# Value projection fed with x before its norm, and every load of the first stage issued at once

**Profiler page.** One profiled execution on the slowest core, in us unless ns is written; L12 is line 12 of the kernel. 1 busy time (PEld: TensorE's weight loads), 2 busy tenths in 40 slices (PEclk: granted clock), 3 DMA queues, 4 the chain that ended last, 5 costly groups with the idle time before them and its releaser, 6 DMA issues.

```text
span 772.6 us, 13907 instructions; the slowest of 8 cores (757.0 to 772.6 us)
## 1 busy us (share of the span) xinstructions
PE 728.9 (94%) x4791; PEld 381.2 (49%) x4872; DVE 426.4 (55%) x613; ACT 339.4 (44%) x486; POOL 312.1 (40%) x310
## 2 busy tenths in 40 slices
PE   3599999999999999999999999999999999999984
PEld 1143455555565445454444444476555555555542
DVE  2435525555564799997243333322465666677574
ACT  1279863333342533333211111143456556655673
POOL 1114424444433555765601110135543655565443
PEclk9799999999999999999999999999999999999997
DMA  7953708111000990100698797459920342442343
GB/s 129 260 155 110 108 2 137 28 28 28 1 1 2 133 166 14 15 14 0 188 252 218 181 228 191 132 91 158 243 43 16 109 124 97 97 120 87 110 111 136
DMA packets 57972, 82.39 MB, mean 107 GB/s; under 512 B 37680, under 2 KB 41392, under 8 KB 55856
## 3 DMA queue, kind: packets, MB, share of 16 engines
q1 hardware_dynamic: 51280, 58.60, 26.7%
q0 software_dynamic: 6624, 22.91, 18.9%
HBM read 78.97 MB, written 16.78 MB: 124 GB/s over the span
## 4 chain that ended last, share of the span: by engine, by line
PE 85%; DMA 6%; DVE 3%; issue 3%; ACT 2%; POOL 0%; DVEq 0%; SPq 0%; POOLq 0%; ACTq 0%
PE ps L1291 33%; PE ps L1353 8%; PE ps L1357 8%; PE ps L1384 7%; PE ps L1392 6%; PE ps L1266 6%; PE ps L1400 6%; PE ps L1434 3%; PE ps L1448 3%; DMA WQ<-w_q 2%; DMA XC<-xt 2%; DVE HT L952 1%; PE ps L1316 1%; DMA WV<-w_v 1%; PE ps L1303 1%
## 5 line engine op out<-in xcount | busy, mean ns | idle before, releaser
L1291 PE MATMUL ps<-HT,UGA 128*128 128x512 bf16 (+1 forms) x624 | 130.0, 359 | 0.9
L848 ACT ACTIVATE PR<-ps 128x2048 bf16<-128x2048 f32 x48 | 90.1, 1877 | 55.6 <-PE ps L1434 55.6
L1291 PEld LDWEIGHTS ps<-HT,UGA 128*128 128x128 bf16 x640 | 61.4, 98 | 54.8 <-issue 1.1
L585 POOL TENSOR_TENSOR YB<-YB,SGF 128x512 bf16<-128x512 bf16 (+1 forms) x40 | 68.1, 1721 | 49.8 <-DVE YB L1061 26.3
L562 POOL TENSOR_TENSOR M<-M,UC 128x512 f32<-128x512 f32 (+1 forms) x40 | 53.9, 1347 | 83.0 <-DVE M L1018 79.5
L1266 PE MATMUL ps<-WV,HT 128*128 128x512 bf16 x282 | 71.8, 405 | 10.4 <-DVE HT L952 5.0
L650 POOL TENSOR_TENSOR Y<-ON,SG 128x512 bf16<-128x512 f32 x28 | 37.9, 1352 | 81.4 <-DVE ON L1123 81.4
L1353 PE MATMUL ps<-WO,YA 128*128 128x512 bf16 x284 | 68.1, 381 | 0.2
L1357 PE MATMUL ps<-WO,YB 128*128 128x512 bf16 x281 | 67.8, 381 | 0.4
L1291 PE MATMUL ps<-HT,WX 128*128 128x512 bf16 (+1 forms) x314 | 65.7, 367 | 0.3
L824 ACT ACTIVATE JUNKO<-XT 128x1024 bf16<-128x1024 f32 x18 | 19.0, 1057 | 105.8 <-DVE XT L1071 105.8
(11 more groups left out here) (128 smaller groups left out, 1104.0 us busy)
## 6 DMA issues: line engine op xcount, KB each, us to landing
XT<-x_tok SPq DMA_DIRECT2D x18, 512.0 KB, 4.5
XC<-xt SPq DMA_DIRECT2D x8, 1024.0 KB, 10.7
x_kept<-XT SPq DMA_DIRECT2D x16, 512.0 KB, 5.0
XR<-x_kept SPq DMA_DIRECT2D x15, 512.0 KB, 4.2
out<-XR SPq DMA_DIRECT2D x15, 512.0 KB, 2.6
UGA<-w_uga POOLq DMA_DIRECT2D x8, 512.0 KB, 7.3
WO<-w_o POOLq DMA_DIRECT2D x8, 512.0 KB, 22.8
WV<-w_v POOLq DMA_DIRECT2D x8, 256.0 KB, 10.8
```

Source lines behind the costliest of these rows:

```text
L585: pool.e.tensor_tensor(out=y, in0=y, in1=SGF[n % 3][:, 0:w], op=ALU.mult).then_inc(yb_done, 1)
L848: act.e.activation(out=PR[i % 2][:, j, :, :].rearrange("p h q -> p (h q)"), in_=PS[:, 0:4, :].rearrange("p b n -> p (b n)"), func=AF.Exp, ...
L1291: m = pe.e.matmul(p[:, 0:size], w(kc), HT[:, kc, n0:n0 + size], start=kc == 0, stop=kc == 7)
```

**Old kernel.**

- Median of 3 runs: 767.09 us (766.98 to 768.62)
- The profiled execution: 774.29 us, span 772.6 us on its slowest core
- TensorE busy: 728.9 us, 94% of the span
- TensorE on the chain that ended last: 85% of the span
- First matmul of the next stage: 106.76 us from the start
- TensorE busy in 0 to 50 us, by tens: 1.86, 5.40, 4.19, 6.67, 9.95 us
- Granted clock in the same tens: 1.00, 1.00, 0.70, 0.67, 0.95
- ScalarE busy in 50 to 80 us, by tens: 9.28, 9.54, 9.57 us

**Task.**

```python
def rms_norm(x, g):
    return x * lax.rsqrt(jnp.mean(x * x, axis=-1, keepdims=True) + EPS) * g

h = rms_norm(x, norm_0)                      # x: (2, 8192, 1024) float32
z = h @ w_in_0                               # 1024 -> 5 * 1024
a_u, a_v, a_gate, b_x, b_gate = split(z)
v = rms_norm(gelu(a_v), a_v_norm_0)          # the first stage makes gelu(a_v)
ya = gelu(a_u) * (w_s @ v + b_s) * silu(a_gate)
yb = multiscale_pool(b_x) @ w_g * b_scale * silu(b_gate)
x = x + concat([ya, yb]) @ w_out_0
# layer 1: norm, windowed attention with gate, output projection, final norm
```

**Change tried.** The value matmuls of chunks 0 to 3 no longer wait for the norm. HT first receives x times the norm's weight (`gained`: for chunks 0 to 2 half of it on ScalarE, half on VectorE, for chunk 3 all on VectorE), and the reciprocal root, one number for each token, is the scale of the gelu. For that it is needed with tokens on partitions: `token_sums` makes it on TensorE, with a 128x128 block of squares as the weights and one column of ones as the moving side, 8 matmuls for each tile; VectorE adds EPS and GpSimd raises to -0.5. The old `sums` stay, since the next stage needs normed x: `front` writes it into HT after the last value matmul of the chunk. Chunk 4 goes the old way. Chunks 1 to 3 of x have buffers of their own, chunk 4 reuses that of chunk 0; the loads of chunks 0 to 3 and of both halves of WV are issued with no wait. The squares of the first four features' blocks of chunks 3 and 4 go to GpSimd. On TensorE, chunks 0 to 2 take the features in steps across tiles, and the order of the groups is new.

```diff
+FIRST = ([('v', 0, 0), ('v', 1, 0), ('r', 0), ('n', 0)] + [('v', t, 0) for t in range(2, 6)]
+         + [('r', 1), ('n', 1)] + [('v', t, 1) for t in range(6)] + [('v', t, 0) for t in range(6, 10)]
+         + [('r', 2), ('n', 2)] + [('v', t, 1) for t in range(6, 10)]
+         + [('v', 10, 0), ('v', 11, 0), ('r', 3), ('v', 12, 0), ('v', 13, 0), ('n', 4), ('n', 5), ('n', 3)]
+         + [('v', t, 1) for t in range(10, 14)] + [('v', t, h) for t in range(14, 18) for h in range(2)])
+FRONT = (0, 1, 4, 2, 3)
+NORM = (0, 1, 4, 2, 5, 3)
...
-    XC = [at(f"XC{i}", [128, 8, 512], F32, Z + 16384 * i) for i in range(2)]
+    XC = [at(f"XC{c}", [128, 8, w], F32, (Z, Z + 16384, 37120, 53504, Z)[c]) for c, (_, w) in enumerate(CH)]
...
     def sp_program(sp):
-        for i in range(4):
-            x_chunk(0, i, 2 * i, 2 * i + 2)
         sp.e.dma_start(out=COLS[:], in_=d_cols[:, :, :]).then_inc(c_cols, 16)
-
-        sp.wait_ge(w_v[1], 16)
-        for i in range(2):
-            x_chunk(1, i, 4 * i, 4 * i + 4)
+        x_chunk(0)
+        x_chunk(1)
+        x_chunk(2)
+        x_chunk(3)
...
-        for c in (2, 3, 4):
-            sp.wait_ge(h_done, 8 * (c - 1))
-            for i in range(2):
-                x_chunk(c, i, 4 * i, 4 * i + 4)
+        sp.wait_ge(h_done, front_n(0))
+        x_chunk(4)
...
     def pool_program(pool):
-        pool.wait_ge(x_in[0][1], 16)
...
-        pool.wait_ge(x_in[1][0], 16)
...
+        w_values(0)
+        w_values(1)
+        pool.wait_ge(mhalf_set, 1)
+        r_power(0)
+        r_power(1)
...
     def act_program(act):
+        def gained(c):
+            n0, w = CH[c]
+            act.wait_ge(c_cols, 16)
+            for kc in (2, 3, 6, 7):
+                act.wait_ge(x_in[c][kc // 4], 16)
+                act.e.activation(out=HT[:, kc, n0:n0 + w], in_=XC[c][:, kc, :], func=AF.Identity,
+                                 scale=COLS[:, 0, kc:kc + 1]).then_inc(xg_act, 1)
...
+        def gelu(t, nb):
             act.wait_ge(pe_grp, N['v', t, nb])
+            if t < 14:
+                act.wait_ge(r_rstd, t + 1)
+            act.e.activation(out=VB[:, t, nb * 512:(nb + 1) * 512], in_=bank('v', t, nb), func=AF.Gelu_apprx_tanh,
+                             scale=MS0[:, t:t + 1] if t < 14 else 1.0).then_inc(v_gelu, 1)
...
     def dve_program(dve):
+        def gained(c):
+            n0, w = CH[c]
+            dve.wait_ge(c_cols, 16)
+            for i in range(2):
+                step = 2 if c < 3 else 4
+                dve.wait_ge(x_in[c][i], 16)
+                dve.e.tensor_tensor(out=HT[:, 4 * i:4 * i + step, n0:n0 + w], in0=XC[c][:, 4 * i:4 * i + step, :],
+                                    in1=COLS[:, 0:1, 4 * i:4 * i + step].rearrange("p o k -> p k o").broadcast_to(
+                                        [128, step, w]), op=ALU.mult).then_inc(xg_dve, 1)
...
+        def r_sum(c):
+            t0, n = TILES[c][0], len(TILES[c])
+            dve.wait_ge(pe_grp, N['r', c])
+            dve.e.tensor_scalar(out=MS0[:, t0:t0 + n], in0=bank('r', c)[:, 0:n], scalar1=EPS, scalar2=None,
+                                op0=ALU.add).then_inc(r_mean, 1)
...
         def front(c):
-            dve.wait_ge(rs_done, c + 1)
+            dve.wait_ge(rs_done, NORM.index(c) + 1)
             dve.wait_ge(c_cols, 16)
+            if c < 4:
+                dve.wait_ge(pe_grp, v_last(c))
...
     def pe_program(pe):
+        def token_sums(c):
+            p = take('r', c)
+            pe.wait_ge(ones_set, 1)
+            for x in range(len(TILES[c])):
+                for kc in range(8):
+                    m = pe.e.matmul(p[:, x:x + 1], squared(c, kc)[:, x * 128:(x + 1) * 128], ONES[:, 0:1],
+                                    start=kc == 0, stop=kc == 7)
+            m.then_inc(pe_grp, 1)
...
+        p = [take('v', t, 0) for t in range(2)]
+        for k in range(0, 8, 2):
+            for t in range(2):
+                v_some(p[t], t, 0, k, k + 2)
+        token_sums(0)
+        sums(0)
+        p = [take('v', t, 0) for t in range(2, 6)]
+        for k in (0, 4):
+            for t in range(2, 6):
+                v_some(p[t - 2], t, 0, k, k + 4)
+        token_sums(1)
+        sums(1)
...
         def features(p, w, c):
             n0, size = CH[c]
+            pe.wait_ge(h_done, front_n(c))
```

More of the change, by code:

```diff
@@ L82, in r2 @@
         G.add([4 + next(ring) % 2], *name)
[L85 to L95, removed]
-    for c in (2, 3, 4):
[L97 to L101, removed]
+    for name in FIRST:
+        r8(*name)
     for b in range(8):
@@ L266, in build @@
     MS2 = at("MS2", [128, 17], F32, C0 + 1184)
-    RS = [at(f"RS{i}", [128, 512], F32, C0 + 1056 + 2048 * i) for i in range(2)]
     BBC = at("BBC", [128, 4, 128], F32, C0 + 5152)
@@ L281, in build @@
     Z = P3 + 16384
-    XC = [at(f"XC{i}", [128, 8, 512], F32, Z + 16384 * i) for i in range(2)]
+    XC = [at(f"XC{c}", [128, 8, w], F32, (Z, Z + 16384, 37120, 53504, Z)[c]) for c, (_, w) in enumerate(CH)]
+    RS = [at(f"RS{i}", [128, 512], F32, (C0 + 1056, C0 + 3104, Z + 39680)[i]) for i in range(3)]
+    RSH = at("RSH", [128, 16], F32, Z + 41728)
+    MS0 = at("MS0", [128, 14], F32, Z + 41792)
     XH = at("XH", [128, 8, 16], F32, Z + 36864)
@@ L329, in sem @@
         return nc.alloc_semaphore(name=name)
-    x_in = [[sem(f"x_in{c}_{i}") for i in range(4 if c == 0 else 2)] for c in range(5)]
+    x_in = [[sem(f"x_in{c}_{i}") for i in range(2)] for c in range(5)]
     c_xh, c_cols, c_bbc, c_edge, c_wst, c_mk, c_sink = (
@@ L357, in build @@
         sem(n) for n in ("ones_set", "eps_set", "mhalf_set", "gvh_done", "bsw_done", "esk_exp", "esk_done", "vv_ones"))
-    sq_act, sq_dve = sem("sq_act"), sem("sq_dve")
-    n_ln = sem("n_ln")
+    sq_act, sq_dve, sq_pool = sem("sq_act"), sem("sq_dve"), sem("sq_pool")
+    xg_act, xg_dve = sem("xg_act"), sem("xg_dve")
+    n_ln, n_mean, r_mean, r_rstd = sem("n_ln"), sem("n_mean"), sem("r_mean"), sem("r_rstd")
     rs_done, h_done = sem("rs_done"), sem("h_done")
@@ L378, in build @@
         sem(n) for n in ("x2_done", "x2_sum", "x2_mean", "x2_rstd", "of_done"))
[L381 removed]
+    frees = {'n': n_mean, 'r': r_mean, 'v': v_gelu, 'u': u_gelu, 'g': g_done, 's': m_done, 'x': bx_done, 'y': sgf_done,
              'o': x1_done, 'kv': vv_done, 'kr': rmul_done, 'rq': rmul_done, 'kn': kn_done,
@@ L413, in ht_n, with front_n, rs_of, v_last @@
         return 16 * (t // 2 + 1)
-    def sp_program(sp):
-        def x_chunk(c, i, k0, k1):
-            w = CH[c][1]
-            sp.e.dma_start(out=XC[c % 2][:, k0:k1, 0:w], in_=chunk_in(c)[:, k0:k1, :]).then_inc(x_in[c][i], 16)
-        for i in range(4):
-            x_chunk(0, i, 2 * i, 2 * i + 2)
+    def front_n(c):
+        return 8 * (FRONT.index(c) + 1)
+    def rs_of(c):
+        return RSH[:] if c == 5 else RS[c % 3][:, 0:CH[c][1]]
+    def v_last(c):
+        return N['v', TILES[c][-1], 1]
+    def sp_program(sp):
+        def x_chunk(c):
+            for i in range(2):
+                sp.e.dma_start(out=XC[c][:, 4 * i:4 * i + 4, :], in_=chunk_in(c)[:, 4 * i:4 * i + 4, :]).then_inc(
+                    x_in[c][i], 16)
         sp.e.dma_start(out=COLS[:], in_=d_cols[:, :, :]).then_inc(c_cols, 16)
-        sp.wait_ge(w_v[1], 16)
-        for i in range(2):
-            x_chunk(1, i, 4 * i, 4 * i + 4)
+        x_chunk(0)
+        x_chunk(1)
+        x_chunk(2)
+        x_chunk(3)
         sp.e.dma_start(out=XH[:], in_=d_xh[:, :, :]).then_inc(c_xh, 16)
@@ L522, in pool_program, with w_values, r_power, v_power @@
         pool.e.memset(MHALF[:], -0.5).then_inc(mhalf_set, 1)
-        pool.wait_ge(x_in[0][1], 16)
-        for i in range(4):
-            pool.e.dma_start(out=WV[:, 0, 2 * i:2 * i + 2, :], in_=d_wv[:, 0, 2 * i:2 * i + 2, :]).then_inc(w_v[i], 16)
-        pool.wait_ge(x_in[1][0], 16)
[L528 to L542, removed]
+        def w_values(h):
+            for i in range(4):
+                pool.e.dma_start(out=WV[:, h, 2 * i:2 * i + 2, :], in_=d_wv[:, h, 2 * i:2 * i + 2, :]).then_inc(
+                    w_v[4 * h + i], 16)
+        def r_power(t):
+            r = MS0[:, t:t + 1]
+            pool.wait_ge(r_mean, chunk_of(t) + 1)
+            pool.e.tensor_tensor(out=r, in0=r, in1=MHALF[:], op=ALU.pow).then_inc(r_rstd, 1)
+        def v_power(t):
             st = ST[:, t:t + 1]
@@ L547, in pool_program, with squares, uga @@
             pool.e.tensor_tensor(out=st, in0=st, in1=MHALF[:], op=ALU.pow).then_inc(v_rstd, 1)
+        def squares(c):
+            for i in range(2):
+                x = XC[c][:, 2 * i:2 * i + 2, :]
+                pool.wait_ge(x_in[c][0], 16)
+                pool.wait_ge(pe_grp, max(N['n', c - 2] if c < 4 else N['n', 2], N['r', c - 2]))
+                pool.e.tensor_tensor(out=SQ[c % 2][:, 2 * i:2 * i + 2, :], in0=x, in1=x,
+                                     op=ALU.mult).then_inc(sq_pool, 1)
+        w_values(0)
[3 more added lines that the diff above has]
+        r_power(1)
```

(256 more changed lines are left out.)

**Outcome.** Run time went up by 1.2%.

| | before | after |
|---|---|---|
| Median | 767.53 us (766.98 to 768.62, 4 runs) | 777.45 us (775.66 to 779.08, 4 runs) |
| Ratio to before | 1 | 1.0121 (95% interval 1.0104 to 1.0138) |
| Profiled execution, span of its slowest core | 774.29 us, 772.6 us | 775.66 us, 774.0 us |
| First matmul of the next stage, slowest of the 8 cores (timeline; the chain puts it at 106.76 before) | 106.59 us | 115.31 us |

The kernel became 1.2% slower, 9.9 us by the medians; the forecast was 762.7 us. The profiled execution of before had one die at a lower granted clock and is itself 7 us above its median, so the two spans are not compared, only the first stage: it ends 115.31 - 106.59 = 8.7 us later, nearly the whole loss.

A forecast was written before the change was run, and what follows sets the result against it. TensorE was taken as the bound, held by arrivals and its clock up to 48.5 us, then nearly always busy. Value matmuls won early, token sums and fewer stalls: 767.1 - 5.9 + 3.5 - 2 = 762.7 us, range 756.5 to 768.5.

The forecast's parts named there:

- The sum's gain of 5.9 us: First stage up to 48.5 us: 90 value matmuls done in place of 63, 27 x 0.22 = 5.9 us won.
- all of its gain before 48 us: First stage: norm off the path and queued loads win 5.9 us by 48.5 us, moving the kernel's end one for one.
- The term of 2 us for fewer later stalls: Later stalls: fewer table loads and the norm off the path save perhaps 2 us.
- A token sum costs 0.055 us: TensorE's 112 new token sums: 0.055 us each; 64 fall in the full stretch, adding 3.5 us.
- The slower way that was named: First stage: x loads delay first weights, TensorE clock low, token sums 0.1 us; about 771 us; slower by over 0.2%: chance 0.22.

**Why the prediction was wrong.**

The forecast was 762.7 us and faster; measured were 777.45 us. The main cause of the slowdown is the squares that the change moved to GpSimd, which stretch VectorE's work of the same time; the loads issued at once come second. With the squares of GpSimd done by ScalarE instead, and nothing else changed, the kernel took 770.08 us, 7.4 us less; with the waits between loads put back alone 773.1 us, 4.3 us less; with both 766.05 us, 11.4 us less and 0.24% faster than the kernel before. So the rest of the new stage is worth 0.24%.

- **The sum's gain of 5.9 us: the two load queues get equal shares of the DMA engines, so the first weights are there by 19 us, x of chunk 1 is scaled at 24, and at 48.5 us 90 value matmuls are done in place of 63.** This step failed: 65 were recorded by then, next to nothing. From 10 to 20 us both queues moved 281 packets, but x in packets of 7.3 KB and the weights in packets of 1.9 KB: 2.06 MB against 0.52 MB. The fourth piece of the first weights let TensorE go on only at 27.9 us. The other half of the step, the arrival of x, was right: forecast at about 21.5 us, landed at 21.2. But x was scaled only from 32.35 us, because VectorE's program has the norm work of chunk 0 ahead of it, and that waited for TensorE's sums behind the late weights. So chunk 1 began at 33.72 us, against 33.58 before. The share has to be worked out from the packets' sizes, and the order within each engine's program has to be followed.
- **The sum had all of its gain before 48 us come from loads that queue up.** Another order of the loads did not bring that gain either. With the waits back and the first weights in time (the fourth piece let TensorE go on at 20.6 us), the bulk of chunk 1 began at 29.33 us and not near 24, as the second half of x of chunk 1 landed only at 27.3, and TensorE then waited 2.7 us for the second half of the weights. Each order makes another load late. The old kernel's DMA engines had already been busy 93% or more in each ten microseconds from 10 to 50 us; the change raised what they moved up to 30 us from 5.49 to 6.81 MB, but most of the gain was x, which did not serve while the weights were missing.
- **The term of 2 us for fewer later stalls: it had no price for GpSimd and VectorE working side by side.** This is where most of the loss lies. Beside the GpSimd squares a VectorE square of 128x1024 took up to 2.9 us in place of 1.2, and an instruction of 0.28 us took 1.98 us; together the scaling of chunk 3, VectorE's squares of chunks 3 and 4 and those of the halo took 16.17 us in place of 9.38. Chunk 4 was scaled about 5 us too late, TensorE paused 1.38 us and three times 0.29 us, and then ran at a granted clock of 0.75 of 2.4 GHz, a mix of 1.2 and 2.4 GHz, from 100 to 110 us: 60 matmuls at 0.284 in place of 0.223 us cost 3.7 us. With two waits of 0.5 and 0.6 us for squares that is 7.1 us, about what the run without GpSimd squares gave back. That VectorE is the link was shown by leaving GpSimd its squares and giving VectorE's own to ScalarE: ratio to before 1.0067 in place of 1.0121, with chunk 4 in time and the clock up. The clock's part is read from the traces and not isolated by a run of its own. In the changed kernel and in the one with the waits back all eight cores show the long pause (1.38 to 1.42 us) and then ten microseconds at 0.66 to 0.90; in the three kernels without that pause every core stays at 1.00 from 80 to 110 us. But a pause is not the whole of it: four cores of the kernel before showed 0.88 or 0.89 from 90 to 100 us with no pause ahead.
- The Trainium skill, page "SBUF — State Buffer", section "SBUF: two separate sides", tells of a pair of ports that GpSimd shares with VectorE as an exclusive lock for the whole instruction, also against a VectorE operation with two inputs in SBUF. The trace agrees: all stretched instructions read two operands from SBUF, and the 0.28 us one ended at 85.21 us, 0.15 us behind the GpSimd square that was under way when it started. No run changed the operands alone, so the lock itself is argued and not shown.
- **A second stall stood in no term.** On every core TensorE paused 2.05 us at 55 us, until ScalarE's gelu freed a bank; on three of the eight the 32 matmuls behind it took about 1.7 us longer than on the other five. The pause stood on all eight cores of every new stage with the loads issued at once (2.04 to 2.14 us), with GpSimd's squares or without, and on none of those with the waits put back, where TensorE waited instead for the second half of the weights, until 48 us at the latest. So it goes with the loads; how much of their 4.3 us it makes, no run shows.
- **A token sum costs 0.055 us, as a 128-column matmul with a new load.** Too high: 32 of them took 0.79 us on the chain, 0.025 us each, so the 64 that the sum charged cost 1.6 us and not 3.5. This miss went the other way.
- **Put into the sum** (an estimate from the slowest cores' rows of the two kernels): 0.4 us won by 48.5 us in place of 5.9; 1.6 us for token sums in place of 3.5; TensorE's pauses from there to the end of the stage 5.4 us against 2.2 before, so 3.2 us lost in place of 2 won; and the clock, which had no term, 1.7 + 3.7 us against some 1.2 before. That makes 8.6 us of the 8.7 by which the stage ended later.
- **The slower way that was named**, x loads that take DMA time from the first weights, had the starved weights right (chunk 0 ended at 29.8 us, later still than the 24 named) and chunk 1 hardly earlier. But it made up its 771 us with dear token sums (0.1 us each; measured 0.025), and TensorE did not stay slow through the stage's gaps: of chunk 1 the first 9 matmuls took 0.40 us each and the next 22 took 0.22. The GpSimd part was in neither branch. The 771 us also lay outside the forecast's own range of 756.5 to 768.5 us, which left out the slower outcomes that had been given a chance of 0.22.

**What to carry to other kernels.**

Before issuing loads earlier, look whether the DMA engines have idle time in the stretch at all; if not, decide which bytes come first, and count in packets: here the queue with the larger packets won, 2.06 against 0.52 MB. Then follow each engine's program to the first instruction that uses the early bytes: x that landed at 21.2 us was first read by VectorE at 32.35. Before giving GpSimd elementwise work, look at what VectorE does in that stretch and how many of its instructions read two operands from SBUF; here the loss was not in GpSimd's row but in what VectorE did behind it: chunk 4 was scaled at 95.54 us in place of 90.76. A pause of one or two microseconds on TensorE should be priced with the clock that may follow it, here 3.7 us behind pauses of 2.3 us; may, for another pause of 2.05 us was followed by slower matmuls on three of the eight cores only.

**What the runs showed of the hardware that was not expected.**

- Two DMA queues with work waiting moved the same number of packets in ten microseconds, whatever their size: 281 and 281 (7.3 and 1.9 KB), and 390 and 388 (4.4 and 1.8 KB) in the old stage with all loads at once.
- The DMA engines moved 1.44 MB in ten microseconds at a busy share of 0.93, and 2.57 MB at 1.01, when more of the packets were large.
- A matmul of one column with a new 128x128 weight load cost 0.025 us in a run of 32, less than half of the 0.055 us of one with 128 columns.
- A VectorE instruction of 0.28 us took 1.98 us beside GpSimd's elementwise work. GpSimd's own times vary too: its 128x1024 squares took from 2.49 to 4.02 us in the changed kernel, and 1.89 us at the shortest in the two others that have them.
- The same pause of 2.05 us on TensorE was followed by 32 matmuls in 8.75 us on three cores and in 7.07 us on five.
